# A decoder layer with a product-key expert mixer: the weighting of one-hot rows on GpSimd in place of ScalarE

## The diff under test

The four 128x128 multiplications of a group by `pickT[:, 2]` leave ScalarE. GpSimd does them as one 128x512 product with a broadcast operand, in place in `ones`. It waits for the group's `Relu` and then signals TensorE. In GpSimd's program the product of group G stands behind the gather of row 12 + 8G/5 (rounded down), counted from unit 8's first: behind rows 12, 13, 15, 16, 18, ... 60, 61 of 64. ScalarE loses the five lines that did this.

```diff
--- before.py
+++ after.py
@@ -99,6 +99,11 @@
 for n in range(2 * LATE_OPS):
     b = n + n // 3 if n < 12 else min(n + 4, PKEYS)
     OPS_AT[b].append(n)
+
+
+WEIGHTED_AT = {}
+for G in range(GROUPS):
+    WEIGHTED_AT.setdefault(12 + G * 8 // 5, []).append(G)
 
 
 def bucket_onehots():
@@ -551,6 +556,11 @@
         def gather(dst, table, unit, k):
             return pool.indirect_dma_start(dst, None, table, bass.IndirectOffsetOnAxis(ap=idx_all[:, PTOP * unit + k:PTOP * unit + k + 1], axis=0))
 
+        def weighted(G):
+            pool.wait_ge(re_ok, G + 1)
+            nc.gpsimd.tensor_tensor(ones[:, 0, G % 2], ones[:, 0, G % 2],
+                                    pickT[:, 2, GTOK * G:GTOK * G + GTOK].unsqueeze(2).to_broadcast([P, GTOK, P]), ALU.mult).then_inc(oh_ok, 1)
+
         for u in range(N_EARLY):
             pool.wait_ge(idx_ok, u + 1)
             for k in range(PTOP):
@@ -558,6 +568,8 @@
                     pool.wait_ge(x1_out, 16)
                 wait(pool, dot_ok, PTOP * u + k - RING_U + 1)
                 gather(u_ring[:, k % RING_U], u_tab, u, k).then_inc(u_in[k % RING_U], 16)
+                for G in WEIGHTED_AT.get(PTOP * (u - PH) + k, ()):
+                    weighted(G)
 
         for n in range(2 * LATE_OPS):
             unit, k = N_EARLY + n // PTOP % N_LATE, n % PTOP
@@ -878,11 +890,6 @@
                 matrices(G - 1)
             act.wait_ge(ab_ok, G + 1)
             nc.scalar.activation(ones[:, :, G % 2], ones[:, :, G % 2], ACT.Relu, scale=-1.0, bias=one_col[:, :]).then_inc(re_ok, 1)
-            act.wait_ge(re_ok, G + 1)
-            for m in range(GTOK):
-                last = nc.scalar.activation(ones[:, 0, G % 2, m], ones[:, 0, G % 2, m], ACT.Copy,
-                                            scale=pickT[:, 2, GTOK * G + m:GTOK * G + m + 1])
-            last.then_inc(oh_ok, 1)
 
         for c in range(3, PH):
             tanh_of(c - 2)
```

## The computation

```python
def peer_ffn(h, w_q, sub_keys, u_tab, v_tab):
    ...
    top_s, pos = lax.top_k(cand_s, PEER_TOPK)
    experts = jnp.take_along_axis(cand_i, pos, axis=-1)
    g = jax.nn.softmax(top_s, axis=-1).astype(h.dtype)
    nch = n // PEER_TCHUNK

    def chunk(args):
        xc, ec, gc = args
        a = jax.nn.gelu(jnp.einsum("td,thkd->thk", xc, u_tab[ec]))
        return jnp.einsum("thk,thkd->td", gc * a, v_tab[ec])
    ...
```

## Where the time went without the edit

| what | us |
|---|---|
| time, median of 3 runs | 2189.78 (2185.82 to 2193.05) |
| the profiled execution's own time | 2191.61 |
| its span | 2190.3 |
| PE busy over the span | 1672.8 |
| DVE busy | 1587.9 |
| ACT busy | 852.3 |
| POOL busy | 402.8 |
| stretch 1250 to 1300: DVE, ACT, PE, POOL busy of 50 | 47.75, 43.10, 15.39, 14.21 |
| stretch 1400 to 1450: DVE, ACT, PE, POOL busy of 50 | 33.85, 25.85, 36.56, 0.32 |

### Profiler output for the unedited kernel

One profiled execution on the slowest core, in us unless ns is written; L12 is line 12 of the kernel. 1 busy time (PEld: TensorE's weight loads), 2 busy tenths in 40 slices (PEclk: granted clock), 3 DMA queues, 4 the chain that ended last, 5 costly groups with the idle time before them and its releaser, 6 DMA issues.

```text
span 2190.3 us, 25820 instructions
## 1 busy us (share of the span) xinstructions
PE 1672.8 (76%) x9820; PEld 1474.6 (67%) x9820; DVE 1587.9 (72%) x1999; ACT 852.3 (39%) x1388; POOL 402.8 (18%) x386
## 2 busy tenths in 40 slices
PE   7999999999999896500000333589999999999996
PEld 6999999999998785400000222478887888888884
DVE  5464444444664379099999999777888888888988
ACT  5444444444433310100000987743443443344333
POOL 0000000000250033033333222111211111212121
PEclk9999999999999898855555555599999999999998
DMA  9556656555559499489999888549999999999995
GB/s 310 155 164 171 174 167 175 168 164 154 173 181 337 135 368 420 153 340 361 375 373 388 327 307 310 209 173 336 389 388 379 397 372 368 374 375 384 362 388 221
DMA packets 310041, 627.67 MB, mean 287 GB/s; under 512 B 10492, under 2 KB 239917, under 8 KB 251470
## 3 DMA queue, kind: packets, MB, share of 16 engines
q0 software_dynamic: 48400, 343.95, 40.9%
q1 hardware_dynamic: 261070, 282.20, 38.3%
q10 hardware_dynamic: 496, 0.58, 0.1%
HBM read 622.45 MB, written 8.44 MB: 288 GB/s over the span
## 4 chain that ended last, share of the span: by engine, by line
PE 66%; DVE 18%; DVEq 4%; issue 4%; ACT 3%; DMA 2%; another core or an unknown queue 1%; POOL 1%; SPq 0%; POOLq 0%; ACTq 0%
PE ps L1567 32%; PE ps L1303 22%; DVE u_ring L1186 11%; PE ps L1485 5%; DVEq L1142 4%; PE ps L1463 3%; PE ps L1545 1%; DMA raw<-in_w_out 1%; DMA v_raw<-in_peer_v 1%; PE ps L1408 1%; ACT ones L874 1%; PE ps L1389 1%; PE ps L1489 1%; PE ps L1398 0%
## 5 line engine op out<-in xcount | busy, mean ns | idle before, releaser
L964 DVE TENSOR_TENSOR w_lo<-raw,w_hi 128x2048 fp32r<-128x2048 f32 x112 | 259.1, 2313 | 332.8 <-ACT w_hi L585 332.7
L1303 PE MATMUL ps<-act_hi,w_hi 128*128 128x256 f32 x1536 | 440.3, 287 | 4.9 <-DVE act_lo L1089 2.9
L1186 DVE CUSTOM_DVE_ANT_0 u_ring<-u_ring,ps 128x2048 f32<-128x2048 f32 x192 | 431.5, 2279 | 10.8 <-issue 10.1
L1303 PE MATMUL ps<-act_hi,w_lo 128*128 128x256 f32 x1536 | 434.6, 283 | 0.0
L1303 PE MATMUL ps<-act_lo,w_hi 128*128 128x256 f32 x1536 | 434.5, 283 | 0.0
L1567 PE MATMUL ps<-v_hi,c_hi 128*128 128x512 f32 x1024 | 404.6, 395 | 8.8 <-DVE c_lo L1265 8.8
L928 ACT ACTIVATE v_hi<-v_raw 128x2048 fp32r<-128x2048 f32 x128 | 245.5, 1918 | 422.6 <-PE ps L1567 415.5
L1567 PE MATMUL ps<-v_hi,c_lo 128*128 128x512 f32 x1024 | 405.6, 396 | 0.0
L1567 PE MATMUL ps<-v_lo,c_hi 128*128 128x512 f32 x1024 | 404.9, 395 | 0.0
L1263 DVE TENSOR_TENSOR v_lo<-v_raw,v_hi 128x2048 fp32r<-128x2048 f32 x128 | 293.8, 2295 | 97.7 <-ACT v_hi L928 97.7
L585 ACT ACTIVATE w_hi<-raw 128x2048 fp32r<-128x2048 f32 x112 | 214.1, 1912 | 263.2 <-PE ps L1303 218.0
(11 more groups left out here) (207 smaller groups left out, 1968.1 us busy)
## 6 DMA issues: line engine op xcount, KB each, us to landing
v_raw<-in_peer_v SPq DMA_DIRECT2D x128, 1024.0 KB, 7.0
raw<-in_w_in SPq DMA_DIRECT2D x80, 1024.0 KB
raw<-in_w_out SPq DMA_DIRECT2D x16, 1024.0 KB
wq_raw<-in_peer_w_q SPq DMA_DIRECT2D x16, 1024.0 KB, 11.0
raw<-in_w_br_a SPq DMA_DIRECT2D x16, 512.0 KB
bias_by_query<-bias_by_distance POOLq DMA_DIRECT2D x1, 4096.0 KB, 20.5
bias_st<-bias_by_query POOLq DMA_DIRECT2D x16, 256.0 KB, 4.6
raw<-in_w_br_b SPq DMA_DIRECT2D x16, 256.0 KB
```

The costliest lines, as they stand in the source:

```text
L964: nc.vector.tensor_tensor(w_lo[:, j % NHL], raw[:, j % NRAW], w_hi[:, j % NHL].bitcast(F32), ALU.subtract).then_inc(lo_done, 1)
L1186: nc.vector.tensor_tensor_reduce(out=u_ring[:, k % RING_U], in0=u_ring[:, k % RING_U], in1=h2p[u // PH], scale=0.5, scalar=0.0, op0=ALU.mu ...
L1303: last = nc.tensor.matmul(out_ap, w_parts[wp][:, slot, k], act_parts[ap][:, k], start=(k == k0 and m == 0), stop=(k == k1 - 1 and m == 2))
```

## Forecast, written ahead of the run

The prediction took ScalarE to bound the kernel after 1358 us, and everything behind to wait for the last coefficients. These come 7 us later, plus 2 us for delayed picks: +9 us, giving 2199 us, range 2190 to 2212.

## On the chip

New time over old: 1.0081, so slower.

| | us |
|---|---|
| before, median of 6 runs | 2185.93 (2184.83 to 2193.05) |
| after, median of 6 runs | 2203.9 (2201.03 to 2213.35) |
| ratio, with its 95% interval | 1.0081 (1.0058 to 1.0103) |
| span of the profiled execution, before and after | 2190.3 and 2199.4 |

A forecast was written before the change was run, and what follows sets the result against it.

The forecast's parts named there:

- ScalarE bounds the end of the stage before: From 1358 us ScalarE sets the pace, its last multiplication ending at 1402.6; VectorE's 5.18 us idle for it could go.
- The loop of a group would not get shorter: One-hot groups: ScalarE saves 1.28 us each, but Relu, product and copy in turn take 5.15 us, against 5.17 before.
- The last two rows would be asked for only behind product 31: GpSimd issues in order, so gathers 62 and 63 go out behind product 31, at 1402.7 and 1403.9.
- Row 62 would land 5.6 us after its issue: Row 62 arrives at 1408.3, two dot products of 2.2 us follow; coefficients at 1413.7 against 1406.5, 7 us later.
- the landing: The time from a gather's issue on GpSimd until its row is there, taken as 5.6 us.
- VectorE's starving would also delay the picks: Picks needed by one exponential on ScalarE come late as VectorE lacks rows; an estimated 2 us more.
- The sum held nothing for GpSimd and VectorE in each other's way: Products running much slower beside VectorE's work would make the loop and the loss grow; no size given.

## Afterwards

### Why the direction and the cause were right, and two terms were too small

The kernel became slower mainly because GpSimd issues in order and the products were placed ahead of the gathers of the last unit while their inputs did not exist yet. The one-hots of the last eight groups could not start before 1359.61 us, the gathers of rows 51 to 63 stood behind them, and VectorE ran out of rows: 13.9 us of waits in the kernel after, none before. With the last eight products alone moved behind later gathers the waits for rows were gone, the last unit took 47.5 us and not 59.8, and the kernel took 2192.16 us, where the kernel before took 2190.48 beside it. With the waits alone, and no product on GpSimd, VectorE waited 12.2 us for rows and the kernel took 2195.4 us, beside the same 2190.48. So the held gathers cost time, shown from both sides, and without them nearly all of the loss is gone; by themselves they gave 4.9 us of time.

**ScalarE bounds the end of the stage before, and the 5.18 us for which VectorE idles there would go.** Right. VectorE's wait for ScalarE fell from 5.2 to 0.4 us; that was worth nothing, as the last dot product started 17.8 us later, at 1415.87 and not 1398.06.

**The loop of a group would not get shorter: 5.15 us forecast, against 5.17.** Nearly right; it is 4.92 us (the one-hots of groups 28 to 31 start at 1383.16, 1388.08, 1393.00, 1397.92). The 0.23 us of difference come mostly from the product: 1.04 us where 1.29 had been taken from an addition of the same size.

**The last two rows would be asked for only behind product 31.** Right. The forecast had the first of them issued at 1402.7, which is 44.6 us behind the start of the last eight groups of one-hots; it was 1404.21, and that is 44.6 us as well.

**Row 62 would land 5.6 us after its issue and only two dot products would be left: coefficients at 1413.7.** The mechanism was right and the size too small; the last coefficients ended at 1419.41. From the start of the last eight groups the forecast gives 55.6 us, or 57.6 with the next term, and it was 59.8. The term that was too small is the landing: the dot product of row 62 began 9.2 us after the row's gather was issued (1404.21 to 1413.45), that of row 63 10.4 us after. When the gather of row 62 was issued five dot products had not begun, those of rows 59 to 63, and not two. The delay had built up earlier: row 57 was issued at 1389.45, and its dot product began at 1400.32, 10.9 us later. The first loads of `v_tab` lay in that time. They start once VectorE has the last expert indices, a step behind the dot product of row 54, and as row 54 came late they started at 1388.27 and not at 1380.51. Between 1388 and 1400 us their queue moved 2.08 MB and that of the gathers 2.59 MB. Before, between 1380 and 1388, when the same loads came, the rows that VectorE was to use next were there already. Rows 59 to 63 then went at 2.43 us each (1406.15, 1408.59, 1411.02, 1413.45, 1415.87), not 2.21, while the DMA engines were full. The stretches of the kernel after (PE, PEld, DVE, ACT, POOL busy, then clock, DMA share, GB/s), and below them a stretch of before:

```profile
1405.00:1410.00 5.00, 1.19 (x6) 0.90 (x5) 3.97 (x5) 0.60 (x1) 3.03 (x4) 0.50 1.02 433
1410.00:1415.00 5.00, 0.00 (x0) 0.00 (x0) 4.72 (x5) 0.00 (x0) 0.00 (x0) 0.50 1.01 426
```

```profile
1400.00:1405.00 5.00, 2.08 (x8) 1.78 (x8) 0.35 (x2) 2.80 (x7) 0.00 (x0) 0.50 0.00 0
```

A row set is 128 x 2048 x 4 bytes = 1.05 MB, and at 433 GB/s that is 2.42 us. Before, the DMA engines moved nothing between 1400 and 1405.

**VectorE's starving would also delay the picks that one exponential on ScalarE waits for, an estimated 2 us.** The delay was there and smaller, and mostly not from starving. The exponential came 1.3 us later behind the start of the last eight groups (14.5 us, and 13.2 before). Of this VectorE's wait for row 51 is 0.44 us and the slower last step of the coefficients beside a product, 1.03 us in place of 0.24, is 0.8. As the last two gathers were issued where the forecast without this term had them, the 2 us only happened to fill part of what the landing term lacked.

**The sum held nothing for GpSimd and VectorE in each other's way; it was named only as what might make the products slow.** This step missed, by the 4.3 us of the first three units. It was not the products that became slower (1.04 us in all 32) but VectorE. VectorE's groups by form, 1200 to 1420 us, in the kernel after and then before:

```profile
L1193 DVE CUSTOM_DVE_ANT_0 u_ring<-u_ring,ps 128x2048 f32<-128x2048 f32 x62 | 140.9, 2280 | 14.4 <-DMA u_ring<-in_peer_u,idx_all 13.9
L1182 DVE TENSOR_TENSOR pick<-pick,ti 128x512 f32<-128x512 f32 x7 | 5.7, 809 | 1.0 <-issue 0.4
...
L1210 DVE SCALAR_TENSOR_TENSOR cw_all<-cw_all,rsum_u,coef 128x16 f32<-128x16 f32 x4 | 3.3, 833 | 0.3
...
L1187 DVE SCALAR_TENSOR_TENSOR idx_all<-key_all 128x16 uint32<-128x16 f32 x7 | 2.0, 292 | 1.0 <-issue 0.4
L1199 DVE SCALAR_TENSOR_TENSOR gel<-gel,dots 128x16 f32<-128x16 f32 x4 | 1.5, 381 | 0.4 <-ACT gel L820 0.4
```

```profile
L1175 DVE TENSOR_TENSOR pick<-pick,ti 128x512 f32<-128x512 f32 x7 | 4.8, 692 | 1.0 <-issue 0.4
...
L1180 DVE SCALAR_TENSOR_TENSOR idx_all<-key_all 128x16 uint32<-128x16 f32 x7 | 1.2, 175 | 1.0 <-issue 0.4
L1203 DVE SCALAR_TENSOR_TENSOR cw_all<-cw_all,rsum_u,coef 128x16 f32<-128x16 f32 x5 | 1.2, 242 | 0.4
L1192 DVE SCALAR_TENSOR_TENSOR gel<-gel,dots 128x16 f32<-128x16 f32 x4 | 0.7, 170 | 5.2 <-ACT gel L808 5.2
```

The last step of the coefficients takes 833 ns on average in place of 242, `idx_all` 292 in place of 175, the gelu's argument 381 in place of 170, one of the `pick` products 809 in place of 692. Those are (0.833 - 0.242) x 4 + (0.292 - 0.175) x 7 + (0.381 - 0.170) x 4 + (0.809 - 0.692) x 7 = 4.8 us, all in instructions that read two operands from SBUF. The dot products, which read one of their two from PSUM, stay at 2.28 us. Of the 4.8 us, 4.1 lie in the first three units, which grew by 4.3 us. With the waits alone, and no product, those units did not grow (155.5 us); with 32 spare products of which nobody waited for a result they grew by 4.6 us, though by other such instructions, and the kernel took 2193.32 us where the kernel before took 2190.48. So the contention is real, and the smaller part.

The Trainium skill, in GPSIMD Engine Reference, Specifications, says that GpSimd's way to SBUF is shared with VectorE, with contention for VectorE instructions in a two-port mode or with two inputs in SBUF. The traces agree: 242 to 833 ns for the one kind, 2.278 to 2.280 us for the dot products with an operand in PSUM.

**The whole.** Forecast 2199 us, 9 above its base of 2189.78; measured 2203.9, which is 14 above that base and 18 above the 2185.93 of all six runs, inside the range of 2190 to 2212. The interval of the ratio gives 12.7 to 22.5 us. The stage is 15.7 us longer in the profiled executions, of which 11.4 lie in the last unit and 4.3 in the three before. The waits alone gave 8.8 us of stage and the spare products alone 4.6, in all 13.4; in time they gave 4.9 and 2.8 us, in all 7.7. So part of the loss appears only when both are there. The last unit gives a reading of it: beside the kernel with the waits alone, the last gather was issued 0.9 us later behind the start of the last eight groups (45.9 and 45.0 us), which is about a product's 1.04, and its dot product began 1.6 us later behind its issue (10.4 and 8.8). In that kernel the loads of `v_tab` had started at 1380.74, and here at 1388.27, in the midst of the late gathers. No run isolates either of the two, so this is argued and not shown. Nor is it shown why the times differ by less than the stages do.

### What to carry to other kernels

An engine that feeds others with gathers should not wait for work so long that the gather behind it comes late: before an operation is put among them, compare when its input is ready with when the next gather must go, also at the point where the two schedules are furthest apart (here 13 rows before the end), and place it there. Moving all products a few rows later took nearly the whole loss away. It still gained nothing over the kernel before (ratio 1.0008): each group went round three engines in 4.92 us where ScalarE had needed 5.17, the last unit was 0.9 us shorter, and the first three were 3.0 us longer. Work on GpSimd also lengthens VectorE's instructions with two SBUF operands, and the transfers that a late step sets off can meet the late gathers.

### What the runs showed of the hardware

- VectorE's instructions with two SBUF operands take longer beside a GpSimd product: a step of 128x16 took 1.03 us when a product of 1.04 us had begun 0.04 us ahead of it, and 0.24 us alone.
- GpSimd can be the one that takes longer. The 32 products of the changed kernel, none of which began while a `TENSOR_TENSOR` or `SCALAR_TENSOR_TENSOR` of VectorE ran, took 1040 to 1049 ns. In the merge of the kernel before, an addition on GpSimd that began just after such an instruction of VectorE took 2.80 us; the shortest of these additions took 0.73 us:

```profile
589.08 2.29 DVE L964 TENSOR_TENSOR w_lo<-raw,w_hi 128x2048 fp32r<-128x2048 f32 x1 [0.81 <-ACT w_hi L585]
...
589.16 2.80 POOL L544 TENSOR_TENSOR msum<-mtmp 128x256 f32<-128x256 f32 x1
```

- The recorded starts do not always tell which of the two takes longer: with the spare products alone, a sum of VectorE that began 0.58 us ahead of a product took 1.92 us in place of 0.41, and the product its usual 1.05.
- A 128x512 addition on GpSimd with an operand that one mask gives to both heads took 1.29 us, a 128x512 product with an operand held along the last axis 1.04 us.
